# A hybrid decoder layer on eight cores: the stages of the next tile's front half are split, and two of them move to two tiles ahead

## The chip, the cores and the metric

The kernel runs on all 8 cores of one Trainium2 chip, each with its own share of the batch and with the same program; no core talks to another. The metric is the device time of the slowest core in microseconds. The engines are called PE (matmul), DVE (vector), ACT (scalar), POOL (general) and SP, which here only issues DMAs. Each engine works off its own list of instructions in the order in which the program emits them, and waits on semaphores.

## The reference, cut to what matters

```python
h = rmsnorm(x, w_norm1)
q, f, i, g | q', k', v', g' = split(h @ w_in)          # 8 x 512 columns
# HGRN2 group, 4 heads: f = lb + (1-lb)*sigmoid(.), k = 1-f
S_t = diag(f_t) S_{t-1} + k_t i_t^T;   o_t = S_t^T q_t
oa = rmsnorm_head(o) * silu(g)
# retention group, 4 heads: rotary on q', k', fixed decay gamma_h
S_t = gamma S_{t-1} + k'_t v'_t^T;     o_t = S_t^T q'_t
ob = groupnorm_head(o) * silu(g')
x = x + concat(oa, ob) @ w_out
x = x + conv_ffn(rmsnorm(x, w_norm2))                  # width-3 conv, silu gate, D_FF 2816
y = rmsnorm(x, w_norm_f)
```

Every core has one prompt of 2048 positions (16 tiles of 128 tokens, states carried from tile to tile) and 16 sample sequences of 8 positions with states of their own, packed into a seventeenth tile.

## The kernel before

The tiles are worked in two groups: tiles 0 to 7, then tiles 8 to 16 (tile 16 is the sample tile). For each group `phase1` (token mixing, L401) runs over all its tiles, then, behind a barrier, `phase2` (the conv FFN, L741). The change touches only `phase1`.

In `phase1` every tile has a front and a back, each a list of closures that emit instructions. The order in which the loop at L719 calls them is the order of the work on every engine; a small planner (`Prog`, L49) only adds semaphore waits from the reads and writes of named buffers. A PSUM bank is a buffer marked `excl` (L309), and L65 makes even a reader of a bank wait for earlier readers on other engines.

The front of a tile:
- **F1a** (L463): DMAs of X and of the rotary table (SP); ACT squares X with a sum, DVE scales the sum, POOL takes the power -1/2, ACT writes the normalized `xn`.
- **F1b** (L471): 8 PE transposes of `xn` into bank 0, one DVE product into `hT`.
- **F2** (L476): 64 PE matmuls (moving size 128) for f into bank 2 and q into bank 1; ACT tanh into `th`. Then for each of 4 heads: ACT `ff` and `kk`, DVE scan `Pc`, reciprocal, `qT`, `kT`, `khT`.
- **F3** (L504): 16 matmuls (moving size 512) for the rotary q and k into banks 3 and 0; 4 transposes of `khT` into bank 2, 4 ACT copies into `ktok`; 8 DVE products `rt`, 4 POOL sums into `qtok` and `ktok`.
- **F4** (L543): 32 matmuls into banks 1, 2, 3, 0; ACT copies (`vv`, `vvh`) and silu (`sg`); 8 transposes of `qtok` and `ktok` into bank 1, 8 ACT copies.

The back of a tile:
- **K1** (L580): 8 score matmuls into banks 4 and 5, 8 DVE mask products `scm`.
- **K2** (L593): 24 matmuls (outputs into banks 6 and 7, state updates into 4 and 5), 8 DVE updates of `S`, 8 POOL casts into `Sb`.
- **K3a** (L667): ACT square `sq` of banks 6 and 7, DVE sum of the same banks (L671), DVE sum of `sq` (L673), small DVE operations, a POOL power, then the DVE chain `og` (L684 to L687) with the gates.
- **K3b** (L689): 8 PE transposes of `og` into bank 4, 2 ACT copies into `ogT`.
- **K4** (L695): 16 matmuls into banks 5 and 6, 2 DVE additions to X.

`xn`, `hT`, `th`, `ff`, `kk`, `RR`, `st` and the rotary table have one buffer each; `qT`, `kT`, `ktok`, `vv`, `sg` and `Pc` have two, by the tile's parity. "Body i" below is pass i of the loop; it works the back of the group's tile i and the front of tile i+1.

Of the kernel before, what the change touches and what calls it, by code (L numbers as in the profile page):

```python
# [204 lines left out]
def build_program(dbg=None):  # L205
# [87 lines left out]
    identb = cbf[:, 0:128]  # L293
# [15 lines left out]
    bB = [Buf("B%d" % i, excl=True) for i in range(8)]  # L309

    def bank(i):
        return PS[:, i * 512:(i + 1) * 512]

    def bankb(i):
        return PSb16[:, i * 1024:(i + 1) * 1024]
# [4 lines left out]
    def tr(out, in_, ident, reads, writes):  # L320
        P.op("pe", lambda e: e.transpose(out=out, in_=in_, identity=ident), reads, writes)  # L321

    def act(out, in_, func, reads, writes, scale=None, bias=None, accum=None):
        kw = {}
        if scale is not None:
            kw["scale"] = scale
        if bias is not None:
            kw["bias"] = bias
        if accum is not None:
            kw["accum_out"] = accum  # L330
        P.op("act", lambda e: e.activation(out=out, in_=in_, func=func, **kw), reads, writes)  # L331
# [13 lines left out]
    def cp(eng, out, in_, reads, writes):  # L345
        if eng == "act":
            P.op("act", lambda e: e.activation(out=out, in_=in_, func=AF.Copy), reads, writes)  # L347
        else:
            P.op(eng, lambda e: e.tensor_copy(out=out, in_=in_), reads, writes)  # L349
# [51 lines left out]
    def phase1(tiles):  # L401
        ntl = len(tiles)
# [16 lines left out]
        khT = mem.alloc("khT", [128, 4, 128], BF16); bkhT = [Buf("khT%d" % h) for h in range(4)]  # L419
# [10 lines left out]
        kT = [mem.alloc("kT", [128, 8, 128], BF16) for _ in range(2)]  # L430
        bkT = [[Buf("kT") for h in range(8)] for p in range(2)]
        ktok = [mem.alloc("ktok", [128, 8, 128], BF16) for _ in range(2)]
        bktok = [[Buf("ktok") for h in range(8)] for p in range(2)]
# [22 lines left out]
        def front(idx):  # L456
            slot, gi = tiles[idx]
            p = idx % 2
# [14 lines left out]
                    tr(bankb(0)[:, k * 128:(k + 1) * 128], xn[:, k * 128:(k + 1) * 128], identb, [bxn, bcbf], [bB[0]])  # L473
                tt("dve", hT[:], bankb(0)[:, 0:1024].rearrange("p (k t) -> p k t", k=8), wn1b, ALU.mult, [bB[0], bsmall], [bhT])

            def F2():  # L476
                for c in (4, 5, 6, 7, 0, 1, 2, 3):
                    bk_ = 1 if c < 4 else 2
                    hh = c % 4
                    for k in range(8):  # L480
                        mm(bank(bk_)[:, hh * 128:(hh + 1) * 128], Win[:, k, c * 128:(c + 1) * 128], hT[:, k, :],
                           k == 0, k == 7, [bWin, bhT], [bB[bk_]])
                act(th[:].rearrange("p h t -> p (h t)"), bank(2)[:, 0:512], AF.Tanh, [bB[2]], [bth], scale=0.5)
                nseg = 16 if samp else 1
                seglen = 128 // nseg
                for h in range(4):
                    qa = bank(1)[:, h * 128:(h + 1) * 128]
                    act(ff[:], th[:, h, :], AF.Identity, [bth, bcst], [bff], scale=c1[:, h:h + 1], bias=c0[:, h:h + 1])
                    act(kk[:], th[:, h, :], AF.Identity, [bth, bcst], [bkk], scale=nc1[:, h:h + 1], bias=c1[:, h:h + 1])
                    for sgi in range(nseg):  # L490
                        a, b_ = sgi * seglen, (sgi + 1) * seglen
                        P.op("dve", (lambda a, b_, h: lambda e: e.tensor_tensor_scan(  # L492
                            out=Pc[p][:, h, a:b_], data0=ff[:, a:b_], data1=zeros[:, a:b_], initial=1.0,
                            op0=ALU.mult, op1=ALU.add))(a, b_, h), [bff, bzeros], [bPc[p][h]])
                    P.op("dve", (lambda h: lambda e: e.reciprocal(out=RR[:], in_=Pc[p][:, h, :]))(h), [bPc[p][h]], [bRR])
                    tt("dve", qT[p][:, h, :], qa, Pc[p][:, h, :], ALU.mult, [bB[1], bPc[p][h]], [bqT[p][h]])
                    tt("dve", kT[p][:, h, :], kk[:], RR[:], ALU.mult, [bkk, bRR], [bkT[p][h]])
                    if gi == 0:
                        tt("dve", q32[:, h, :], qa, Pc[p][:, h, :], ALU.mult, [bB[1], bPc[p][h]], [bq32[h]])
                        tt("dve", k32[:, h, :], kk[:], RR[:], ALU.mult, [bkk, bRR], [bk32[h]])  # L500
                    if not samp:
                        ts("dve", khT[:, h, :], kT[p][:, h, :], Pc[p][:, h, 127:128], None, ALU.mult, None, [bkT[p][h], bPc[p][h]], [bkhT[h]])

            def F3():  # L504
                for (c0_, bk_) in [(2048, 3), (2560, 0)]:
                    for k in range(8):
                        mm(bank(bk_)[:, 0:512], hT[:, k, :], Win[:, k, c0_:c0_ + 512], k == 0, k == 7, [bWin, bhT], [bB[bk_]])
                for h in range(4):
                    if samp:
                        tr(bankb(2)[:, h * 128:(h + 1) * 128], kT[p][:, h, :], identb, [bkT[p][h], bcbf], [bB[2]])  # L510
                    else:
                        tr(bankb(2)[:, h * 128:(h + 1) * 128], khT[:, h, :], identb, [bkhT[h], bcbf], [bB[2]])
                for h in range(4):
                    cp("act", ktok[p][:, h, :], bankb(2)[:, h * 128:(h + 1) * 128], [bB[2]], [bktok[p][h]])
                for (bk_, ci, si_, isq) in [(3, 0, 1, True), (0, 2, 3, False)]:
                    src = bank(bk_)[:, 0:512].rearrange("p (h d) -> p h d", h=4)
                    x1 = src[:, :, 0:64]
                    x2 = src[:, :, 64:128]
                    cs = rp[:, ci, :].rearrange("p (h d) -> p h d", h=4)
                    sn = rp[:, si_, :].rearrange("p (h d) -> p h d", h=4)  # L520
                    ro = 0 if isq else 4
                    tv = [rt[ro + i][:].rearrange("p (h d) -> p h d", h=4) for i in range(4)]
                    if isq:
                        d1, d2, bdst = qtok[:, :, 0:64], qtok[:, :, 64:128], [bqtok]
                    else:
                        d1, d2, bdst = ktok[p][:, 4:8, 0:64], ktok[p][:, 4:8, 64:128], bktok[p][4:8]
                    tt("dve", tv[0], x1, cs, ALU.mult, [bB[bk_], brope[p]], [brt[ro]])
                    tt("dve", tv[1], x2, sn, ALU.mult, [bB[bk_], brope[p]], [brt[ro + 1]])
                    tt("dve", tv[2], x1, sn, ALU.mult, [bB[bk_], brope[p]], [brt[ro + 2]])
                    tt("dve", tv[3], x2, cs, ALU.mult, [bB[bk_], brope[p]], [brt[ro + 3]])  # L530
                    tt("pool", d1, tv[0], tv[1], ALU.subtract, [brt[ro], brt[ro + 1]], bdst)
                    tt("pool", d2, tv[2], tv[3], ALU.add, [brt[ro + 2], brt[ro + 3]], bdst)
                    if gi == 0:
                        tf = [rtf[i][:].rearrange("p (h d) -> p h d", h=4) for i in range(4)]
                        dst32, bd32 = (q32tok, bq32tok) if isq else (k32tok, bk32tok)
                        tt("dve", tf[0], x1, cs, ALU.mult, [bB[bk_], brope[p]], [brtf[0]])
                        tt("dve", tf[1], x2, sn, ALU.mult, [bB[bk_], brope[p]], [brtf[1]])
                        tt("dve", tf[2], x1, sn, ALU.mult, [bB[bk_], brope[p]], [brtf[2]])
                        tt("dve", tf[3], x2, cs, ALU.mult, [bB[bk_], brope[p]], [brtf[3]])
                        tt("dve", dst32[:, :, 0:64], tf[0], tf[1], ALU.subtract, [brtf[0], brtf[1]], [bd32])  # L540
                        tt("dve", dst32[:, :, 64:128], tf[2], tf[3], ALU.add, [brtf[2], brtf[3]], [bd32])
# [26 lines left out]
                        cp("dve", q32[:, 4 + h, :], bank(2)[:, h * 128:(h + 1) * 128], [bB[2]], [bq32[4 + h]])  # L568
                        cp("dve", k32[:, 4 + h, :], bank(3)[:, h * 128:(h + 1) * 128], [bB[3]], [bk32[4 + h]])

            return [F1a, F1b, F2, F3, F4]

        def back(idx):
            slot, gi = tiles[idx]
# [136 lines left out]
        P.op("pool", lambda e: e.memset(mem_mv[:, 44:48], 0.0), [], [bmv])  # L711
        fronts = [front(i) for i in range(ntl)]
        backs = [back(i) for i in range(ntl)]
        for c in fronts[0]:
            c()
        if ntl > 1:
            fronts[1][0]()
        ck(2)
        for idx in range(ntl):  # L719
            K1, K2, K3a, K3b, K4 = backs[idx]  # L720
            nf = fronts[idx + 1] if idx + 1 < ntl else None
            if nf:
                nf[1]()
            K1()
            if nf:
                nf[2]()
            K2()
            if nf:
                nf[3]()
            K3a()  # L730
            if nf:
                nf[4]()
            K3b()
            if idx + 2 < ntl:
                fronts[idx + 2][0]()
            K4()
            if idx == ntl - 2 or ntl == 1:
                load_wfi(0)
                pref["wfi"] = True
# [273 lines left out]
```

How the kernel before makes its waits and increments, by code:

```python
                def body(eng):  # L134
# [6 lines left out]
                            if not d.inc:  # L141
                                continue
                            if d.eng == e and e in ("pe", "sp") and not op.dma:
                                continue
                            k = ("e", d.eng)
                            if k not in need or need[k][1] < d.incval:
                                need[k] = (esem[d.eng], d.incval)
                        for k, (s, v) in need.items():
                            if waited.get(k, 0) >= v:
                                continue
                            eng.wait_ge(s, v)
                            waited[k] = v
                        ins = op.fn(eng)
                        if op.dma:
                            ins.then_inc(dsem[op.dmasem.sem], 16)
                        elif op.inc:
                            ins.then_inc(esem[e], 1)
                    if e == "sp":
                        for b in dma_bufs:
                            eng.wait_ge(dsem[b.sem], b.semcnt)
                        for e2 in ENGS:
                            if e2 == "sp":
                                continue
                            tot = sum(1 for o in ops[e2] if o.inc and not o.dma)
                            if tot:
                                eng.wait_ge(esem[e2], tot)
```

## Time and profile before

| | us |
|---|---|
| median of 2 runs | 1699.61 (1697.4 to 1701.81) |
| the profiled execution's own time | 1718.09 |
| span of its slowest core (core 2) | 1716.6 |
| span of the fastest core (core 1) | 1676.4 |
| PE busy / DVE busy / ACT busy / POOL busy | 1122.6 / 896.8 / 582.0 / 392.9 |
| share of the chain that ended last: PE / DVE / waiting for nothing shown / DMA | 45% / 19% / 10% / 10% |
| issue to landing, X / rotary table, median | 5.4 / 3.8 |

All rows are of core 2 of the profiled execution; times are microseconds from the span's start. A row of the timeline that ends in x8 merges 8 instructions; in brackets stands how long the engine had been idle and what ended that. L340, L331 and L318 are the lines of helpers that record every tensor operation, activation and matmul, so operations are told apart by their tiles. The bodies of `phase1` with a next tile lie between 111 and 359 us and between 816 and 1112 us.

### The profile page before, as it was taken

Reading aid. Unit: us, or ns where it says so; the run is one execution under the profiler, and the core shown is the slowest. Engines: PE = TensorE matmul, PEld = TensorE weight load, DVE = VectorE, ACT = ScalarE, POOL = GpSimd, SP = SyncE. Lnnn points to the kernel's source line nnn. Section 1 sums busy time; section 2 is a strip of 40 time slices with the busy share of each in tenths; the row PEclk is TensorE's granted clock in tenths of the full one; section 3 lists DMA queues with packets and bytes.
Section 4 is the critical chain, followed back from the end, with each engine's and each line's share of the span. In section 5 each row is a group of like instructions: output and inputs, shape, how many; then the busy total and the mean of one; then the engine's idle time right before and its main releaser. Section 6 shows DMA issues by size and latency. Waiting matters only on the chain.

```text
span 1716.6 us, 23114 instructions; the slowest of 8 cores (1676.4 to 1716.6 us)
## 1 busy us (share of the span) xinstructions
PE 1122.6 (65%) x6132; PEld 552.9 (32%) x6132; DVE 896.8 (52%) x1929; ACT 582.0 (34%) x1368; POOL 392.9 (23%) x1167
## 2 busy tenths in 40 slices
PE   0276776744699699805776677524346889749986
PEld 0143343322333234304433344211123333313433
DVE  0165566634447186603666556646334455428754
ACT  0033433424414054302444333203233232615435
POOL 1011111232215153400122111300012222404422
PEclk9988888877777699956788877655567777959988
DMA  9810000093000911495001000297440000191110
GB/s 163 125 50 26 25 26 25 13 154 62 0 1 7 163 34 50 79 200 101 26 25 50 25 25 14 54 185 204 118 68 1 1 1 1 29 172 21 50 50 23
DMA packets 69280, 104.97 MB, mean 61 GB/s; under 512 B 3608, under 2 KB 37784, under 8 KB 69152
## 3 DMA queue, kind: packets, MB, share of 16 engines
q0 software_dynamic: 25312, 55.58, 21.2%
q1 hardware_dynamic: 43840, 47.92, 8.8%
q8 instruction: 52, 0.85, 0.2%
q14 instruction: 76, 0.62, 0.1%
HBM read 140.47 MB, written 18.59 MB: 93 GB/s over the span
## 4 chain that ended last, share of the span: by engine, by line
PE 45%; DVE 19%; issue 10%; DMA 10%; ACT 6%; another core or an unknown queue 5%; POOL 4%; DVEq 1%; SPq 0%; ACTq 0%; POOLq 0%
PE ps L318 42%; DMA RA_wfi<-w_fi 4%; PE ps L321 4%; DVE og L340 3%; DVE rt L340 2%; DVE cc L343 2%; DVE Pc L492 2%; ACT xn L331 2%; DMA Sin<-sr 2%; POOL mv L340 1%; DMA nhs<-Sin 1%; ACT ogT L331 1%; DMA X<-x 1%; DVE mv L673 1%
## 5 line engine op out<-in xcount | busy, mean ns | idle before, releaser
L318 PE MATMUL ps<-h2T,RA_wfi 128*128 128x512 bf16 (+1 forms) x1760 | 385.3, 383 | 38.3 <-DMA RA_wfi<-w_fi 21.6
L343 DVE SCALAR_TENSOR_TENSOR cc<-ps,convw,cc 128x511 f32<-128x511 f32 x352 | 259.3, 747 | 114.1 <-ACT carry L347 63.9
L331 ACT ACTIVATE cc<-ps,convw 128x512 f32<-128x512 f32 (+1 forms) x220 | 155.8, 713 | 300.9 <-PE ps L318 281.2
L318 PEld LDWEIGHTS ps<-h2T,RA_wfi 128*128 128x128 bf16 x1760 | 170.9, 106 | 247.2 <-issue 162.9
L318 PE MATMUL ps<-Wfo,actT 128*128 128x512 bf16 x748 | 197.1, 428 | 28.4 <-DVE actT L340 28.4
L318 PE MATMUL ps<-RA_win,hT 128*128 128x512 bf16 x816 | 215.1, 428 | 0.0
L340 DVE TENSOR_TENSOR X<-ps,X 128x512 f32<-128x512 f32 x102 | 70.4, 691 | 177.8 <-PE ps L318 151.3
L340 POOL TENSOR_TENSOR cc<-cc,hl 128x2 f32<-128x2 f32 x352 | 87.2, 248 | 323.9 <-DVE cc L343 297.6
L318 PE MATMUL ps<-hT,RA_win 128*128 128x128 bf16 x1088 | 71.5, 233 | 94.3 <-DMA RA_win<-w_in 78.0
L318 PEld LDWEIGHTS ps<-Wfo,actT 128*128 128x128 bf16 x748 | 79.3, 107 | 144.0 <-issue 109.3
L318 PEld LDWEIGHTS ps<-RA_win,hT 128*128 128x128 bf16 x816 | 86.4, 108 | 112.6 <-issue 64.7
L321 PE MATMUL ps<-cbf,xn 128*128 128x128 bf16 x272 | 29.4, 275 | 138.7 <-ACT xn L331 138.7
L318 PE MATMUL ps<-Wout,ogT 128*128 128x512 bf16 x272 | 98.2, 540 | 29.1 <-ACT ogT L331 25.6
L335 POOL TENSOR_SCALAR hl<-carry,convw 128x2 f32<-128x2 f32 x352 | 107.7, 306 | 29.4 <-POOL hl L335 29.2
L492 DVE TENSOR_TENSOR_SCAN Pc<-ff,zeros 128x128 f32<-128x128 f32 (+1 forms) x128 | 38.0, 297 | 123.7 <-ACT ff L331 116.9
L349 POOL CAST Sb<-S 128x128 bf16<-128x128 f32 x128 | 32.6, 296 | 303.1 <-PE ps L321 275.1
L331 ACT ACTIVATE xn<-X 128x1024 bf16<-128x1024 f32 x51 | 53.9, 1057 | 137.2 <-DVE X L340 84.3
L318 PEld LDWEIGHTS ps<-hT,RA_win 128*128 128x128 bf16 x1088 | 69.0, 105 | 96.9 <-issue 96.9
L340 POOL TENSOR_TENSOR st<-st,cst 128x1 f32<-128x1 f32 x51 | 28.1, 552 | 261.3 <-DVE st L337 261.2
L331 ACT ACTIVATE th<-ps 128x512 f32<-128x512 f32 x17 | 10.2, 598 | 190.7 <-PE ps L318 190.7
L321 PEld LDWEIGHTS ps<-cbf,xn 128*128 128x128 bf16 x272 | 23.4, 123 | 149.5 <-issue 147.4
L331 ACT ACTIVATE sgl<-cc 128x512 bf16<-128x512 f32 (+1 forms) x110 | 62.1, 565 | 25.5 <-POOL cc L340 25.5
(119 smaller groups left out, 1422.7 us busy)
## 6 DMA issues: line engine op xcount, KB each, us to landing
RA_wfi<-w_fi POOLq DMA_DIRECT2D x64, 352.0 KB, 19.7
RA_win<-w_in POOLq DMA_DIRECT2D x8, 2048.0 KB, 46.7
Wfo<-w_fo POOLq DMA_DIRECT2D x4, 2816.0 KB, 27.5
X<-x SPq DMA_DIRECT2D x17, 512.0 KB, 5.4
rope<-rope SPq DMA_DIRECT2D x17, 512.0 KB, 3.8
y<-yb SPq DMA_DIRECT2D x17, 512.0 KB, 2.6
Wout<-w_out POOLq DMA_DIRECT2D x2, 2048.0 KB, 63.2
Sin<-sh SPq DMA_DIRECT2D x16, 256.0 KB, 3.0
```

Of the source, the lines that this page charges most:

```text
L318: P.op("pe", lambda e: e.matmul(out, lhsT=lhsT, rhs=rhs, start=start, stop=stop), reads, writes)
L321: P.op("pe", lambda e: e.transpose(out=out, in_=in_, identity=ident), reads, writes)
L331: P.op("act", lambda e: e.activation(out=out, in_=in_, func=func, **kw), reads, writes)
L335: P.op(eng, lambda e: e.tensor_scalar(out=out, in0=in0, scalar1=s1, scalar2=None, op0=op0), reads, writes)
L340: P.op(eng, lambda e: e.tensor_tensor(out=out, in0=in0, in1=in1, op=op), reads, writes)
L343: P.op("dve", lambda e: e.scalar_tensor_tensor(out=out, in0=in0, scalar=scalar, in1=in1, op0=op0, op1=op1), reads, writes)
L349: P.op(eng, lambda e: e.tensor_copy(out=out, in_=in_), reads, writes)
L492: P.op("dve", (lambda a, b_, h: lambda e: e.tensor_tensor_scan(out=Pc[p][:, h, a:b_], data0=ff[:, a:b_], data1=zeros[:, a:b_], initial=1.0 ...
L673: P.op("dve", lambda e: e.tensor_reduce(out=mv[:, 8:16], in_=sq[:].rearrange("p (h d) -> p h d", h=8), axis=mybir.AxisListType.X, op=ALU.a ...
```

## The change

F2 is cut in two: F2m (the matmuls and the tanh) and F2e (all the rest). The `khT` transposes and their copies leave F3 and become F3t, which uses bank 3 and is called after F4. The loop now takes F1a, F1b and F2m from tile i+2 in body i; F2e, F3, F4 and F3t stay with tile i+1. No buffer is added, and the arithmetic is the same.

```diff
-            def F2():
+            def F2m():
                 for c in (4, 5, 6, 7, 0, 1, 2, 3):
...
                 act(th[:].rearrange("p h t -> p (h t)"), bank(2)[:, 0:512], AF.Tanh, [bB[2]], [bth], scale=0.5)
+
+            def F2e():
                 nseg = 16 if samp else 1
...
             def F3():
...
-                for h in range(4):
-                    if samp:
-                        tr(bankb(2)[:, h * 128:(h + 1) * 128], kT[p][:, h, :], identb, [bkT[p][h], bcbf], [bB[2]])
-                    else:
-                        tr(bankb(2)[:, h * 128:(h + 1) * 128], khT[:, h, :], identb, [bkhT[h], bcbf], [bB[2]])
-                for h in range(4):
-                    cp("act", ktok[p][:, h, :], bankb(2)[:, h * 128:(h + 1) * 128], [bB[2]], [bktok[p][h]])
...
-            return [F1a, F1b, F2, F3, F4]
+            def F3t():
+                for h in range(4):
+                    if samp:
+                        tr(bankb(3)[:, h * 128:(h + 1) * 128], kT[p][:, h, :], identb, [bkT[p][h], bcbf], [bB[3]])
+                    else:
+                        tr(bankb(3)[:, h * 128:(h + 1) * 128], khT[:, h, :], identb, [bkhT[h], bcbf], [bB[3]])
+                for h in range(4):
+                    cp("act", ktok[p][:, h, :], bankb(3)[:, h * 128:(h + 1) * 128], [bB[3]], [bktok[p][h]])
+
+            return [F1a, F1b, F2m, F2e, F3, F4, F3t]
...
-        for c in fronts[0]:
-            c()
+        F1a_, F1b_, F2m_, F2e_, F3_, F4_, F3t_ = range(7)
+        f0 = fronts[0]
+        for j in (F1a_, F1b_, F2m_, F2e_, F3_, F4_, F3t_):
+            f0[j]()
         if ntl > 1:
-            fronts[1][0]()
+            fronts[1][F1a_]()
+            fronts[1][F1b_]()
+            fronts[1][F2m_]()
...
         for idx in range(ntl):
             K1, K2, K3a, K3b, K4 = backs[idx]
             nf = fronts[idx + 1] if idx + 1 < ntl else None
-            if nf:
-                nf[1]()
+            nn = fronts[idx + 2] if idx + 2 < ntl else None
             K1()
             if nf:
-                nf[2]()
+                nf[F2e_]()
             K2()
             if nf:
-                nf[3]()
+                nf[F3_]()
+            if nn:
+                nn[F1a_]()
             K3a()
             if nf:
-                nf[4]()
+                nf[F4_]()
+                nf[F3t_]()
+            if nn:
+                nn[F1b_]()
+                nn[F2m_]()
             K3b()
-            if idx + 2 < ntl:
-                fronts[idx + 2][0]()
             K4()
```

## Rows read from the trace of the kernel before

**Rows 1.** Busy time by engine in one body, core 2; columns named in first line.
```profile
core 2: us, PE busy (x) PEld busy (x) DVE busy (x) ACT busy (x) POOL busy (x), PEclk, DMA share, GB/s
...
215.00:250.20 35.20, 25.81 (x192) 14.37 (x189) 22.49 (x60) 14.33 (x35) 6.91 (x14) 0.85 0.10 31
```
**Rows 2.** Chain of waits, body 2; columns: start us, us, what.
```profile
215.10 1.21 DVE hT L340
...
216.44 4.75 PE ps L318 x82
...
241.92 0.62 PE ps L321 x8
...
244.23 5.29 PE ps L318 x16
```
**Rows 3.** Timeline of DVE: first scan of bodies; columns: start, us, engine, operation [idle before].
```profile
111.43 0.42 DVE L492 TENSOR_TENSOR_SCAN Pc<-ff,zeros 128x128 f32<-128x128 f32 x1 [2.23 <-ACT ff L331]
...
219.83 0.42 DVE L492 TENSOR_TENSOR_SCAN Pc<-ff,zeros 128x128 f32<-128x128 f32 x1 [1.95 <-ACT ff L331]
...
255.04 0.42 DVE L492 TENSOR_TENSOR_SCAN Pc<-ff,zeros 128x128 f32<-128x128 f32 x1 [1.95 <-ACT ff L331]
...
326.96 0.42 DVE L492 TENSOR_TENSOR_SCAN Pc<-ff,zeros 128x128 f32<-128x128 f32 x1 [1.95 <-ACT ff L331]
...
816.57 0.42 DVE L492 TENSOR_TENSOR_SCAN Pc<-ff,zeros 128x128 f32<-128x128 f32 x1 [3.11 <-ACT ff L331]
...
1071.92 4.34 DVE L492 TENSOR_TENSOR_SCAN Pc<-ff,zeros 128x8 f32<-128x8 f32 x16 [2.27 <-ACT ff L331]
```
**Rows 4.** Timeline of DVE, body 2: rotary products, reductions, gated output.
```profile
230.25 2.73 DVE L340 TENSOR_TENSOR rt<-ps,rope 128x256 bf16<-128x256 f32 x8
...
232.90 1.21 DVE L671 TENSOR_REDUCE mv<-ps 128x8 f32<-128x1024 f32 x1
...
234.21 1.22 DVE L673 TENSOR_REDUCE mv<-sq 128x8 f32<-128x1024 f32 x1
...
240.82 0.95 DVE L340 TENSOR_TENSOR og<-og,sg 128x512 bf16<-128x512 bf16 x2
```
**Rows 5.** Timeline of ACT, body 2.
```profile
226.09 0.49 ACT L331 ACTIVATE kk<-th,cst 128x128 f32<-128x128 f32 x1 [0.96 <-DVE kT L340]
...
229.66 1.05 ACT L331 ACTIVATE sq<-ps 128x1024 f32<-128x1024 f32 x1
...
243.99 1.05 ACT L331 ACTIVATE xn<-X 128x1024 bf16<-128x1024 f32 x1
...
246.22 1.15 ACT L331 ACTIVATE xn<-X,st 128x1024 bf16<-128x1024 f32 x1 [1.09 <-POOL st L340]
```
**Rows 6.** Timeline of POOL, body 2.
```profile
232.58 1.48 POOL L340 TENSOR_TENSOR ktok<-rt,rt 128x256 bf16<-128x256 bf16 x2
...
245.53 0.54 POOL L340 TENSOR_TENSOR st<-st,cst 128x1 f32<-128x1 f32 x1 [7.21 <-DVE st L337]
```
**Rows 7.** Timeline of PE: F2, F3, F4 of body 2, two cold starts, slowest K4.
```profile
74.20 5.04 PE L318 MATMUL ps<-hT,RA_win 128*128 128x128 bf16 x64 [61.24 <-DMA RA_win<-w_in]
...
216.44 3.73 PE L318 MATMUL ps<-hT,RA_win 128*128 128x128 bf16 x64 [1.25 <-DVE hT L340]
...
221.35 3.62 PE L318 MATMUL ps<-RA_win,hT 128*128 128x512 bf16 x16
...
228.71 9.69 PE L318 MATMUL ps<-RA_win,hT 128*128 128x512 bf16 x32
...
781.36 6.50 PE L318 MATMUL ps<-hT,RA_win 128*128 128x128 bf16 x64 [16.76 <-DMA RA_win<-w_in]
...
985.76 6.66 PE L318 MATMUL ps<-Wout,ogT 128*128 128x512 bf16 x16 [1.71 <-ACT ogT L331]
```
**Rows 8.** Granted clock (PEclk) of K4's first part, body 2, columns as in Rows 1.
```profile
244.20:246.90 2.70, 2.67 (x7) 1.02 (x8) 0.15 (x1) 1.61 (x3) 0.54 (x1) 0.51 0.00 0
```
**Rows 9.** Timeline of PE and DVE, where K4, scores and scm follow directly.
```profile
351.71 6.15 PE L318 MATMUL ps<-Wout,ogT 128*128 128x512 bf16 x16 [1.71 <-ACT ogT L331]
...
358.64 1.66 DVE L340 TENSOR_TENSOR scm<-ps,cbf 128x128 bf16<-128x128 f32 x8
```

## The prediction

> **What bounds the kernel now.** I read the page first: no engine is above two thirds of the span, so the question is which waits follow each other. The busy times of one steady body say the same: of its 35.2 us PE works 25.8, DVE 22.5, ACT 14.3 and POOL 6.9 [rows 1]. The chain of waits then shows a loop through DVE and PE. From a body's first scan to the end of its `og` products DVE is almost always at work (21.94 us, 219.83 to 241.77) [rows 3, 4]; from there to the next body's first scan DVE waits on PE and ACT: 2.46 us to the start of K4 (transposes at 241.92, then `ogT`), 5.29 us of K4 and 5.52 us for F1b, `hT`, the first half of F2, tanh and `ff` [rows 2, 3]. The sum is 35.21, the distance of two first scans (219.83 and 255.04). What the change can win lies in those 13.3 us; what it can lose, too.
>
> First scans at 111.43 and 326.96 bound six such periods in group one, those at 816.57 and 1071.92 seven in group two [rows 3]: 215.5 + 255.4 = 470.9 us, 36.2 us each. Only these 13 periods get work for two tiles ahead.
>
> **The change, part by part.** I follow one period of the new order from its first scan, called 0, with durations of body 2.
>
> F2m(i+1) and its tanh lie one body earlier, so F2e can start on DVE without them. In their place K1(i) and `scm`(i) stand before the first scan. Up to the end of `rt` DVE does the same work in the same order: end at 232.98 - 219.83 = 13.15 [rows 4].
>
> *F1a moves in front of K3a.* It issues two DMAs, two ACT passes over X, one tiny DVE operation and one POOL power. The DMAs cost nothing: no other DMA stands between their old and new place on SP, the table waited for the same `rt` before, and 3.8 us to land is covered by a whole body. The first ACT pass falls into idle time after the last `kk` (226.09) [rows 5]. The second is the trouble. The DVE scaling stands behind `S` and `rt`; the POOL power stands behind the `ktok` sums, which end at 234.06 [rows 6]; it takes 0.54, the second ACT pass follows 0.15 later and takes 1.15 [rows 5, 6], so it ends at 235.90. Only then can ACT, in its order, do `sq`: 1.05, to 236.95, where it began at 229.66 before [rows 5]. And not only the sum of `sq` waits for it, but the sum of the bank itself (L671) too, since a bank makes a reader wait for readers on other engines. With 0.1 for the way to DVE it starts at 237.05 instead of 232.90 [rows 4]: **4.15 us of new stall** in each period. Bounds: 0, should the whole normalization find room beside `rt`, and 4.15, as POOL's order is fixed; I take 4.15. Queued behind `sq` on ACT are F4's copies, which the gates and bank 1 wait for. The waiting PE loses nothing by it: F4 may start when the last `qT` has read bank 1, at the latest when `khT` freed it before (228.71), lasts 9.69 [rows 7], and the products with the gates now come at 240.82 + 4.15 = 244.97, over 6 us behind F4's end. The end of `og` is at 21.94 + 4.15 = 26.1.
>
> *F1b and F2m now stand before K3b.* `hT` comes behind `og` on DVE, and PE may not take the `og` transposes until the 64 matmuls that need `hT` are through. `hT` to PE is 1.34 us (215.10 to 216.44) [rows 2]: F2m starts at 27.4. Its length depends on the clock. At 216.44 it took 3.73, after a pause of 1.25; after long pauses it took 5.04 and 6.50 [rows 7]. Here PE has only transposes between F4's end, near 18.6, and 27.4. I take 5.04, ends 3.73 and 6.50: F2m ends at 32.5. Before, half of F2 was on the path and the scores and `scm` lay beside the rest.
>
> *K3b, K4, K1, `scm`.* Transposes to K4's start is 2.31 (241.92 to 244.23) [rows 2]: 34.8. K4 took 5.29 there, and its first 2.7 us had a granted clock of 0.51, the lower level of 1.2 GHz, after 5.4 us with eight transposes and two pauses [rows 2, 8]. After F2m the pause is 2.3 us, nearer to the 1.25 behind which F2 ran at 3.73; sixteen such matmuls at full clock are F3's 3.62 [rows 7]. I take 3.62, ends 3.62 and 6.66 [rows 7]: 38.4. From K4's end over the addition to X to the first `scm` is 0.78 (351.71 + 6.15 to 358.64), and `scm` takes 1.66 [rows 9]. The next scan starts at 38.4 + 0.78 + 1.66 = **40.9**.
>
> *F3t.* The `khT` transposes no longer hold F4 back. That is worth under 1 us on PE, which has room there; the four copies go behind `sg` on ACT and must be done before tanh, with some 5 us of slack before F2m. Counted as nothing; if the slack went, the copies' own time, under 1 us, would be the price.
>
> *Ends of a group.* Before the first scan of each group, from `hT` on, the new order has 1.34 + 5.04 + 0.45 + 1.66 = 8.5 us (0.45 for the scores is an estimate: 8 of the 64 matmuls of F2, 3.73 / 8), the old had 4.73 (215.10 to 219.83): 3.8 for each group, together 7.6. The body before a group's last has no tile two ahead and no new stall, and its joint already was K4, scores, `scm`: no change. The weight load for the FFN starts behind F4 and keeps its distance to the end.
>
> **The sum.** 13 x 40.9 = 531.7; less 470.9 is 60.8; with 7.6 it is 68 us. Against the profiled execution's own 1718.1 that is 1786; it lies 18.5 above the median of the runs shown (1699.6), from which I count: **1768 us**, 4% slower.
>
> **Rivals.**
> - *Full clock on both.* F2m 3.73 and K4 3.62 give 39.6, 43.9 us over the periods and 5 at the ends: 1749. For it: F4, F3t, F1b and F2m stand together. Against: `hT` parts them. The Trainium skill, "Perfetto Trace Analysis", Matmul Optimizations, says that PE scales power with utilization, so matmuls should be issued back to back in batches; by it the grouping would give this rival. The trace agrees that K4 is slow after a pause (0.51) [rows 8], and speaks against its being reached, by the 8 us between F4 and F2m.
> - *Low clock on both.* F2m 6.50, K4 6.66: 45.4, or 119 us plus 11: 1829. For it: both lengths occur [rows 7]. Against: the short pause before K4.
> - *No stall at `sq`.* 40.9 - 4.15 = 36.75: 7 us plus 8, so 1715, within 2%. It needs the second ACT pass over before 232.9; POOL's `ktok` end at 234.06 [rows 6] is against it.
> - *Faster: the og transposes don't wait for F2m.* If `hT` is made while POOL works on the power in K3a, F2m runs beside `og`, and the end of `og` leads straight to K4. With no stall the period is 21.94 + 2.46 + 5.29 + 0.78 + 1.66 = 32.1: 13 x 32.1 - 470.9 = -54, so 1646. It decides where the new stall and the wait for F2m together take under 1.5 us a period (33.6 is the 2% line). Against: `hT` is emitted behind all of K3a on DVE. The Trainium skill, "TensorE: Matmul & The Clock Gate", Part 2, step by step, says that only weight loads are pulled ahead and matmuls stay in program order; by it this rival is out on PE too. In the trace the PE rows stand in emitted order.
> - *It doesn't do what it says.* F2m does run a body earlier, but no buffer is added, so nothing more than F2m can run ahead; that is in the sum.
>
> **How the numbers follow.** Forecast 0.50; full clock 0.17; low clock 0.13; no stall 0.11; faster 0.05; the rest, 0.04, on the slow side from waits I have not seen. A change of 2% (34 us) is about what a measurement tells from none. Slower by over 2%: 0.50 + 0.17 + 0.13 + 0.04 = 0.84; within 2%: 0.11; faster: 0.05. The range takes in the first two cases and low clock on one of the two blocks (K4 at 5.29 and F2m at 6.50 make 44.0, or 1813): 1730 to 1820.
>
> **What would show it.** Step by step in the new trace: distances of first scans of 40 to 42 us; DVE idle some 4 us before L671, released by ACT's `sq`, and `sq` directly behind the second `xn` pass; PE idle some 8 us less its transposes before F2m, released by `hT`; F2m near 5 us and K4 under 4; `scm` right behind the last addition to X. I am wrong if L671 follows `rt` without a gap, if the `og` transposes run before F2m, or if the periods stay below 37 us.

## The result and the profile after

The changed kernel is slower: 1787.8 us median (11 runs) against 1710.3 us for the kernel before on the same chips (10 runs), a ratio of 1.0413 with a 95% interval of 1.0365 to 1.0461. That ratio is below the one of the two medians because it, like every ratio below, leaves out executions in which the cores of one die ran at a lower granted clock and longer; one profile comes from such an execution, that of the run with K3b ahead of F2m, and is read on core 1, on the die that was not slowed. The forecast was 1768 against 1699.6, a ratio of 1.040. The medians of the kernel before differ by 2% between the sets of runs told below (1684 to 1716 us), so each kernel is compared with the kernel before by its ratio within a set.

The page shows at a glance that no work was added: PE 1129.9 us busy after 1122.6, DVE 894.0 after 896.8. The span of the slowest core grew by 58 us all the same.

```profile
span 1774.7 us, 23033 instructions; the slowest of 8 cores (1739.0 to 1774.7 us)
...
PE 1129.9 (64%) x6132; PEld 572.4 (32%) x6132; DVE 894.0 (50%) x1929; ACT 574.3 (32%) x1368; POOL 391.1 (22%) x1167
```

The timeline of DVE, first scans of the first and last of the periods counted before, and of one in the middle (core 1, the slowest; columns as in [rows 3]):

```profile
109.76 0.41 DVE L494 TENSOR_TENSOR_SCAN Pc<-ff,zeros 128x128 f32<-128x128 f32 x1
...
240.01 0.41 DVE L494 TENSOR_TENSOR_SCAN Pc<-ff,zeros 128x128 f32<-128x128 f32 x1
...
281.72 0.41 DVE L494 TENSOR_TENSOR_SCAN Pc<-ff,zeros 128x128 f32<-128x128 f32 x1
...
364.23 0.41 DVE L494 TENSOR_TENSOR_SCAN Pc<-ff,zeros 128x128 f32<-128x128 f32 x1
...
856.44 0.41 DVE L494 TENSOR_TENSOR_SCAN Pc<-ff,zeros 128x128 f32<-128x128 f32 x1
...
1142.75 4.33 DVE L494 TENSOR_TENSOR_SCAN Pc<-ff,zeros 128x8 f32<-128x8 f32 x16
```

Six periods in group one take 254.5 us (42.4 each), seven in group two 286.3 (40.9 each): 540.8 us where it was 470.9 [rows 3], 69.9 more. The scans no longer wait for ACT's `ff`: DVE comes to them straight from `scm`. At the two starts of a group (first scan of the front to the first scan counted) 10.2 us were added: 38.5 and 34.5 us after 32.5 and 30.3. The span grew by 22 us less than these two sums: in this one execution the first scan came 7.7 us sooner (it waits for the first weights), the stretch from group one's last scan to group two's first took 1.6 us less, and from the last scan counted to the end it took 12.7 us less. Most of that lies in the weight loads and in the FFN, which the change doesn't touch; why they took less is not shown. Over the eight cores of the same two executions the periods grew by 66.7 us in the mean (468.3 to 535.0) and the starts by 7.7, and the spans by 61; 1.0413 on 1699.6 makes 70.

The body from 240.01, DVE, ACT and POOL, to set against [rows 4 to 6]:

```profile
250.41 2.73 DVE L340 TENSOR_TENSOR rt<-ps,rope 128x256 bf16<-128x256 f32 x8
253.07 0.14 DVE L337 TENSOR_SCALAR st<-st 128x1 f32<-128x1 f32 x1
257.03 1.22 DVE L675 TENSOR_REDUCE mv<-ps 128x8 f32<-128x1024 f32 x1 [3.83 <-ACT sq L331]
...
264.96 0.95 DVE L340 TENSOR_TENSOR og<-og,sg 128x512 bf16<-128x512 bf16 x2
265.83 1.22 DVE L340 TENSOR_TENSOR hT<-ps,small 128x1024 bf16<-128x1024 bf16 x1
```

```profile
246.66 1.04 ACT L331 ACTIVATE xn<-X 128x1024 bf16<-128x1024 f32 x1
...
254.87 1.15 ACT L331 ACTIVATE xn<-X,st 128x1024 bf16<-128x1024 f32 x1 [7.08 <-POOL st L340]
255.93 1.00 ACT L331 ACTIVATE sq<-ps 128x1024 f32<-128x1024 f32 x1
```

```profile
252.75 1.47 POOL L340 TENSOR_TENSOR ktok<-rt,rt 128x256 bf16<-128x256 bf16 x2
254.18 0.55 POOL L340 TENSOR_TENSOR st<-st,cst 128x1 f32<-128x1 f32 x1
```

Read them from the bottom. The first ACT pass (246.66) finds idle time, but its result is scaled on DVE at 253.07, behind `rt`. POOL ends `ktok` at 254.22, and the power of tile i+2 starts right behind it, at 254.18. ACT has been idle for 7.08 us when the power is there, writes `xn`, and only then `sq`. DVE is idle for 3.83 us ahead of L675 (the L671 of before), released by `sq`. The same 3.82 to 3.94 us stands ahead of L675 in all 13 bodies with a tile two ahead, and no idle time in the others with a prompt tile.

PE in the same body, to set against [rows 2, 7 and 9]:

```profile
248.21 8.87 PE L318 MATMUL ps<-RA_win,hT 128*128 128x512 bf16 x32 [2.95 <-DVE qT L340]
...
260.49 0.61 PE L321 MATMUL ps<-cbf,xn 128*128 128x128 bf16 x8
267.19 6.39 PE L318 MATMUL ps<-hT,RA_win 128*128 128x128 bf16 x64 [6.09 <-DVE hT L340]
273.42 0.61 PE L321 MATMUL ps<-cbf,og 128*128 128x128 bf16 x8
...
275.74 3.61 PE L318 MATMUL ps<-Wout,ogT 128*128 128x512 bf16 x16 [1.71 <-ACT ogT L331]
279.19 0.61 PE L318 MATMUL ps<-qT,kT 128*128 128x128 bf16 x8
```

F4 waits 2.95 us for the last `qT`, which reads bank 1, and no longer for `khT`. Between F1b and F2m PE is idle for 6.09 us, released by `hT`. The `og` transposes wait behind F2m until 273.42, 7.5 us after `og` is done at 265.91. The windows of PE's clock over these stretches (columns as in [rows 1]; PEclk is third from the end) show F2m starting at the lower level, 1.2 GHz, and K4 wholly at the upper:

```profile
260.40:267.10 6.70, 0.61 (x8) 0.46 (x8) 4.23 (x8) 1.99 (x12) 1.65 (x1) 0.66 0.00 0
267.10:270.60 3.50, 3.41 (x33) 3.44 (x34) 0.00 (x0) 0.00 (x0) 0.00 (x0) 0.50 0.00 0
270.60:273.50 2.90, 2.90 (x36) 2.90 (x35) 0.00 (x0) 0.60 (x1) 0.00 (x0) 0.62 0.02 6
...
275.80:280.00 4.20, 4.00 (x24) 1.93 (x23) 1.17 (x2) 0.56 (x2) 0.00 (x0) 1.00 0.00 0
```

### The profile page after: what moved, and what is told of

It is laid out like the page before. It is cut to its first block, busy times and chain, and to the rows that moved or that the text cites. A ratio compares the mean times of both kernels' runs of the same rounds, so it can differ in the third digit from the quotient of the medians.

```text
span 1774.7 us, 23033 instructions; the slowest of 8 cores (1739.0 to 1774.7 us)
## 1 busy us (share of the span) xinstructions
PE 1129.9 (64%) x6132; PEld 572.4 (32%) x6132; DVE 894.0 (50%) x1929; ACT 574.3 (32%) x1368; POOL 391.1 (22%) x1167
## 4 chain that ended last, share of the span: by engine, by line
PE 47%; DVE 17%; issue 10%; DMA 9%; ACT 7%; POOL 4%; another core or an unknown queue 4%; DVEq 1%; SPq 0%; ACTq 0%; POOLq 0%
PE ps L318 44%; DMA RA_wfi<-w_fi 4%; PE ps L321 3%; DVE og L340 2%; ACT xn L331 2%; DVE cc L343 2%; DVE Pc L494 2%; DVE scm L340 1%; POOL mv L340 1%; DMA Sin<-sr 1%; ACT ogT L331 1%; DMA nhs<-Sin 1%; DVE mv L677 1%; DVE mv L675 1%
## 5 line engine op out<-in xcount | busy, mean ns | idle before, releaser
L318 PE MATMUL ps<-h2T,RA_wfi 128*128 128x512 bf16 (+1 forms) x1760 | 374.7, 377 | 33.6 <-DMA RA_wfi<-w_fi 19.2
L318 PE MATMUL ps<-RA_win,hT 128*128 128x512 bf16 x816 | 226.3, 445 | 76.7 <-DVE qT L340 72.1
L318 PE MATMUL ps<-Wfo,actT 128*128 128x512 bf16 x748 | 192.2, 420 | 31.6 <-DVE actT L340 31.6
L318 PE MATMUL ps<-hT,RA_win 128*128 128x128 bf16 x1088 | 100.0, 280 | 154.4 <-DVE hT L340 84.9
L318 PEld LDWEIGHTS ps<-hT,RA_win 128*128 128x128 bf16 x1088 | 97.5, 131 | 157.3 <-issue 157.3
L318 PE MATMUL ps<-Wout,ogT 128*128 128x512 bf16 x272 | 74.4, 436 | 29.1 <-ACT ogT L331 25.6
L331 ACT ACTIVATE xn<-X,st 128x1024 bf16<-128x1024 f32 x34 | 39.0, 1147 | 142.9 <-POOL st L340 140.0
L331 ACT ACTIVATE th<-ps 128x512 f32<-128x512 f32 x17 | 10.2, 597 | 204.8 <-PE ps L318 204.8
L340 POOL TENSOR_TENSOR mv<-mv,cst 128x8 f32<-128x8 f32 x17 | 28.0, 1648 | 199.7 <-DVE mv L340 199.7
```

The lines of the kernel that those rows point to most:

```text
L318: P.op("pe", lambda e: e.matmul(out, lhsT=lhsT, rhs=rhs, start=start, stop=stop), reads, writes)
L340: P.op(eng, lambda e: e.tensor_tensor(out=out, in0=in0, in1=in1, op=op), reads, writes)
```

## The experiments

"Periods" below are the same 13 distances of first scans. Each kernel but the first is an edit of the changed kernel. There are three sets of runs: the stall alone, the stall out, K3b ahead of F2m and F3t undone share one (the kernel before 1715.7 us), 12 matmuls, both repairs, `hT` ahead of `og` and scores early another (1702.2), 24 matmuls and the last kernel a third (1684.0). The comments in the diffs were added here, and `...` marks what is left out.

**The stall alone, put into the kernel before.**

```diff
             if nf:
                 nf[3]()
+            if idx + 2 < ntl:
+                fronts[idx + 2][0]()
             K3a()
...
             K3b()
-            if idx + 2 < ntl:
-                fronts[idx + 2][0]()
             K4()
```

> The kernel before, with one move alone: F1a of tile i+2 is called ahead of K3a and no longer ahead of K4. F2, F1b and K3b keep their places. Theory A (the second xn pass holds up sq, and sq the sum of the bank at L671): DVE idles about 4.1 us before L671 in each of 13 periods, released by ACT's sq, so 13 x 4.15 = 54 us, a ratio of 1.03 to the kernel before. Theory B (the loss of the change comes from F2m and the clock alone, the xn pass finds cover): no idle time before L671, ratio 1.00.

Measured: ratio 1.0297 (1.0171 to 1.0423), periods 527.9 us, 57 more than before. DVE and ACT of one body:

```profile
248.09 2.73 DVE L340 TENSOR_TENSOR rt<-ps,rope 128x256 bf16<-128x256 f32 x8
250.74 0.14 DVE L337 TENSOR_SCALAR st<-st 128x1 f32<-128x1 f32 x1
254.72 1.22 DVE L671 TENSOR_REDUCE mv<-ps 128x8 f32<-128x1024 f32 x1 [3.84 <-ACT sq L331]
```

```profile
252.56 1.15 ACT L331 ACTIVATE xn<-X,st 128x1024 bf16<-128x1024 f32 x1 [3.92 <-POOL st L340]
253.62 1.00 ACT L331 ACTIVATE sq<-ps 128x1024 f32<-128x1024 f32 x1
```

The same idle time (3.84 us, released by `sq`) stands in a kernel in which F2 and K3b are where they were. Theory B is out: one early call, adding no work, costs 3% (1.7 to 4.2%).

**The stall taken out of the changed kernel.**

```diff
             if nn:
-                nn[F1a_]()
+                nn[F1r_]()          # the DMA of the rotary table alone
             K3a()
...
             K3b()
+            if idx + 3 < ntl:
+                fronts[idx + 3][F1a_]()
             K4()
```

> The changed kernel, with F1a of a tile (all but the DMA of the rotary table) called one body earlier still, ahead of K4, where ACT and POOL are idle. Theory A: L671's counterpart follows rt at once, periods fall by 4.1 us from about 41.5 to 37.4, so 53 us of the 70 come back: ratio about 1.01 to the kernel before. Theory B: under 10 us come back, ratio 1.035 or more. Should the shorter pause ahead of F2m also keep the clock up, another 1 to 2 us a period go, ratio 1.00.

Measured: ratio 1.0139 (1.0087 to 1.0190), periods 487.8 us, 53 less than the changed kernel, 4.1 each, and no idle time ahead of the sum. The 4.1 is a mean of two unlike groups: 5.0 in group one, where the changed kernel had some slow bodies, and 3.2 in group two, which is the stall of 3.8 less F2m's longer time there (6.0 to 6.6 us after 5.4 to 5.6). So the shorter pause ahead of F2m (3.9 to 5.5 us) gave no clock back; in group two it cost some. What is left, 17 us, is the price of the order of F2m, K3b, K4, K1 and `scm`.

**K3b ahead of F2m.**

```diff
             if nn:
                 nn[F1b_]()
-                nn[F2m_]()
             K3b()
+            if nn:
+                nn[F2m_]()
             K4()
```

> The changed kernel, with K3b called between F1b and F2m, not behind F2m. Theory A (what stands between the end of og and K4 is a sum of hT, F2m, the og transposes and ogT, because PE works in emitted order): ogT is now written beside F2m and the 2.3 us from the og transposes to K4 leave each of 13 periods, 30 us, ratio about 1.024. Theory B (F2m's length and the stall at sq are all of it): ratio stays at 1.04.

Measured: ratio 1.0309 (1.0119 to 1.0499), too wide to tell 1.024 from 1.04. The profile tells more. On core 1 the periods sum to 501.2 us, 39.6 less than the changed kernel. The part around the move:

```profile
212.16 1.22 DVE L340 TENSOR_TENSOR hT<-ps,small 128x1024 bf16<-128x1024 bf16 x1
212.39 1.01 PE L321 MATMUL ps<-cbf,og 128*128 128x128 bf16 x8 [5.07 <-DVE og L340]
...
213.50 1.47 ACT L331 ACTIVATE ogT<-ps,small 128x512 bf16<-128x512 bf16 x2 [4.97 <-PE ps L321]
213.52 5.04 PE L318 MATMUL ps<-hT,RA_win 128*128 128x128 bf16 x64
...
218.39 4.37 PE L318 MATMUL ps<-Wout,ogT 128*128 128x512 bf16 x16
```

The transposes go while `hT` is made, `ogT` is written beside F2m, and K4 follows F2m at once. 2.3 us a period make 30 of the 39.6; the rest goes with a shorter F2m, 4.6 to 6.1 us in the whole rows here where it was 5.4 to 6.7; why it is shorter was not tested.

**F3t undone.** The `khT` transposes and copies stand in F3 again, in bank 2, and F3t is empty:

```diff
             def F3():
...
+                for h in range(4):
+                    if samp:
+                        tr(bankb(2)[:, h * 128:(h + 1) * 128], kT[p][:, h, :], identb, [bkT[p][h], bcbf], [bB[2]])
+                    else:
+                        tr(bankb(2)[:, h * 128:(h + 1) * 128], khT[:, h, :], identb, [bkhT[h], bcbf], [bB[2]])
+                for h in range(4):
+                    cp("act", ktok[p][:, h, :], bankb(2)[:, h * 128:(h + 1) * 128], [bB[2]], [bktok[p][h]])
...
             def F3t():
+                pass
```

> The changed kernel, with the khT transposes and copies back inside F3, in bank 2. Theory A: F4 starts 0.3 to 0.8 us later on PE, where there is room, so the ratio stays at 1.04 within its interval. Rival: F3t matters, because its copies stand ahead of tanh or because F4 starts earlier; then the ratio moves by more than 0.005 either way.

Measured: ratio 1.0412 (1.0325 to 1.0499) against 1.0413, periods 536.1 against 540.8 us. The cores of the changed kernel alone differ more than that (530 to 541 us). This part of the change is worth nothing that shows, within an interval of 0.9% either way.

**PE's pause filled, 12 matmuls.** They write bank 2 from the identity and a weight, and nobody reads the result.

```diff
             if nn:
                 nn[F1b_]()
+                for k in range(12):
+                    mm(bank(2)[:, 0:512], identb, Wout[:, k % 8, 0:512], True, True, [bcbf, bWout], [bB[2]])
                 nn[F2m_]()
```

> The changed kernel plus 12 matmuls of moving size 512 behind F1b in each body with a tile two ahead; they write bank 2 from constants and nobody reads it, so only PE's pause ahead of F2m is filled. Theory A (F2m is 5.4 to 6.7 us long because PE's clock is low when it starts): F2m goes down to 3.7 us, the period by 1.5 to 2.5 us, and 20 to 30 us of the 70 come back: ratio about 1.027. Rival (F2m is long for another reason, or the matmuls run late and hold F2m up): F2m stays above 5 us, ratio 1.04 or more.

Measured: ratio 1.0402 (1.0336 to 1.0469), periods 536.8 us. The forecast failed, and three bodies of the same run say why. Timeline of PE, fill and F2m:

```profile
262.40 3.71 PE L318 MATMUL ps<-Wout,cbf 128*128 128x512 bf16 x12
268.29 3.73 PE L318 MATMUL ps<-hT,RA_win 128*128 128x128 bf16 x64 [2.18 <-DVE hT L340]
...
348.02 3.73 PE L318 MATMUL ps<-hT,RA_win 128*128 128x128 bf16 x64 [3.69 <-DVE hT L340]
...
912.86 2.75 PE L318 MATMUL ps<-Wout,cbf 128*128 128x512 bf16 x12
919.67 5.35 PE L318 MATMUL ps<-hT,RA_win 128*128 128x128 bf16 x64 [4.06 <-DVE hT L340]
```

In the first the fill ran late and slowly, left a pause of 2.18 us, and F2m took 3.73. In the last it ran fast, was over 4.06 us ahead of `hT`, and F2m took 5.35; in eight of the thirteen bodies the pause was 3.7 to 4.1 us and F2m took 5.35 or 5.36. But the length of the pause isn't all of it: in the second F2m took 3.73 behind a pause of 3.69, and in the first three bodies of group one 6.5 to 6.7 behind 3.1 to 3.4. The fill left PE idle for 3 to 4 us in twelve of thirteen bodies, so the run didn't test what it was made for. That led to the next.

**PE's pause filled, 24 matmuls** (the same edit with `range(24)`).

> The changed kernel with 24 instead of 12 of the matmuls behind F1b that nobody reads. In the run with 12 they were over 4.06 us ahead of F2m in most bodies, which then took 5.35 us, and 2.18 us ahead of it in one, where it took 3.73. Theory A (F2m's length is the clock left by PE's pause): with 24 the pause is near 1.5 us in every body, F2m takes 3.73, the period falls by 1.6 us to about 39.1, 21 us less than with 12: ratio 1.027. Rival (the long F2m has another reason): F2m stays at 5.3, ratio 1.04.

Measured: ratio 1.0271 (1.0245 to 1.0296), periods 508.9 us, 27.9 less than with 12.

```profile
930.14 3.73 PE L318 MATMUL ps<-hT,RA_win 128*128 128x128 bf16 x64 [1.10 <-DVE hT L340]
```

```profile
930.14:933.80 3.66, 3.66 (x66) 3.66 (x67) 0.00 (x0) 0.60 (x1) 0.00 (x0) 1.00 0.02 4
```

F2m is 3.73 us in all 13 rows of the periods, here at a granted clock of 1.00, and the kernel with 24 useless matmuls more in each of 13 bodies is 1.4% faster than the one without (1.0271 / 1.0413, from two sets of runs; the intervals don't meet). So F2m's surplus over 3.73 is the lower clock level in part of it, mostly at its start, and matmuls ahead of it hold the upper one. In group two, where K4 took 3.61 in both kernels, this is 1.75 us a period (286.3 to 274.1 us); with the slow K4 of a few bodies of group one, 32 us leave the periods. The Trainium skill, "Perfetto Trace Analysis", Matmul Optimizations, asks for matmuls back to back in batches since PE's power follows its use. This pair of runs agrees, and shows that a batch in the program is none on the engine when a wait for another engine parts it.

**Both repairs.** F1a one body earlier, and K3b between F1b and F2m.

> The changed kernel with both repairs: F1a one body earlier and K3b between F1b and F2m. Theory A (the two prices add, since one lies ahead of og and the other behind it): 540.8 - 53 - 33 = 455 us in the 13 periods against 470.9 before, with some 8 us more at the groups' starts a ratio of 0.995. Rival (they overlap, the shorter body only shows the next wait): ratio 1.01 as with F1a early alone.

Measured: ratio 0.9955 (0.9925 to 0.9985), periods 446.8 us. The two prices add: 540.8 less the 53.0 and the 39.6 of the single repairs is 448.2. F2m took 4.9 to 5.4 us here behind a pause of only 0.3 to 0.5; ahead of that PE had only transposes and a longer pause, and F2m began at the lower level:

```profile
938.67 0.61 PE L321 MATMUL ps<-cbf,og 128*128 128x128 bf16 x8 [3.68 <-DVE og L340]
939.80 5.11 PE L318 MATMUL ps<-hT,RA_win 128*128 128x128 bf16 x64 [0.53 <-DVE hT L340]
```

```profile
939.80:942.40 2.60, 2.60 (x25) 2.60 (x26) 0.00 (x0) 0.94 (x2) 0.00 (x0) 0.50 0.00 0
```

Against the run with F1a early alone it is 1.8% and 41 us of periods, so K3b's place does matter, which the ratio of the run with that move alone was too wide to say. With both, the order is 24 us better in the periods than before; 10 us are lost again at the groups' starts (38.5 and 34.7 us).

**`hT` ahead of `og`.** On top of F1a early: a second `hT`; F1b in bank 4 and between the halves of F4; K3a cut behind POOL's power; F2m behind F3t.

```diff
             K3a()                    # up to POOL's power
             if nf:
                 nf[F4_]()            # now the first 16 matmuls and their copies
+            if nn:
+                nn[F1b_]()           # bank 4, hT[p]
+            K3a2()                   # the rest, from L684 on
+            if nf:
+                nf[F4b_]()
                 nf[F3t_]()
             if nn:
-                nn[F1b_]()
                 nn[F2m_]()
             K3b()
+            if idx + 3 < ntl:
+                fronts[idx + 3][F1a_]()
```

> A version that should beat both: F1a early, a second hT buffer, F1b into bank 4 in the middle of F4, hT made while DVE waits for POOL's power in K3a, F2m directly behind F4 and F3t and so beside og. Theory A (what the change lacked is hT ahead of og): F2m runs near 3.7 us at full clock beside og, nothing stands between the og transposes and K4, period 21.9 + 2.5 + 3.6 to 5.3 + 0.8 + 1.7 = 30.5 to 32.2, so 397 to 419 us against 470.9: ratio 0.96 to 0.97. Rival (F4's end or ACT's copies hold F2m and so K3b back): period 35 or more, ratio 0.99 or more.

Measured: ratio 0.9708 (0.9653 to 0.9763), periods 411.3 us; 30.4 to 30.9 in group two, 33.9 in the first four of group one, where F2m took 4.37 us at a granted clock of 0.81 and K4 5.7; on four of the eight cores those bodies had no such loss (30.7 us a period in the mean of group one). The timeline around the move, DVE and PE:

```profile
911.06 1.23 DVE L340 TENSOR_TENSOR og<-ps,mv 128x1024 bf16<-128x1024 f32 x1
911.06 3.74 PE L318 MATMUL ps<-hTalias,RA_win 128*128 128x128 bf16 x64
...
914.63 0.61 PE L321 MATMUL ps<-cbf,og 128*128 128x128 bf16 x8
...
916.95 3.61 PE L318 MATMUL ps<-Wout,ogT 128*128 128x512 bf16 x16 [1.71 <-ACT ogT L331]
```

F2m now runs at 3.74 us beside `og`, and the transposes follow `og` directly. This is what the change wanted. It needed a buffer and a place for `hT` that doesn't lie behind `og`.

**Scores early.** On top of that: K1 and `scm` of the next tile ahead of K3b (banks 0 and 5), K4 in banks 6 and 7, the additions to X behind the second head of the next F2e.

> The kernel of the run before with K1 and scm of the next tile called ahead of K3b (banks 0 and 5), K4 moved to banks 6 and 7, and the additions to X called behind the second head of the next F2e. Theory A (DVE waits only because K4, K1 and scm follow each other): DVE goes from og to scm to the next scan without waiting for K4, period 25 to 28 us, 13 x (36.2 - 26.5) = 126 us less: ratio about 0.93. Rival (PE becomes the bound, at some 26 to 30 us of work a period): period 29 to 31, ratio 0.95 to 0.96.

Measured: ratio 0.9605 (0.9558 to 0.9653), periods 397.7 us (30.6 each). The size was that of the rival, but its reason was not: PE was busy for 23.5 us of a body of 30.4, and the waits of this run, over six periods of group two, name two new ones (columns: who waited for whom, us in total, times, longest).

```profile
PE ps L318 <- DVE X L340: 30.9, 6, 5.2
...
DVE Pc L503 <- ACT ff L331: 14.8, 6, 2.5
```

**The two waits taken away.** The additions to X behind the first head; the two ACT passes of F1a, in the body of its tile i+2 again, apart: one behind K2, one behind `sq`.

> The kernel with K1 and scm early, with two moves: the additions to X behind the first head of F2e and not the second, and the first ACT pass of F1a behind K2, the second behind sq, so neither stands ahead of ff. In the run before PE waited 5.2 us a period for the additions to X (K2 needs banks 6 and 7), and DVE 2.5 us for ff. Theory A (these two waits set that kernel's period of 30.4): period 27.5 to 28.5, 13 x 2.4 = 31 us less, ratio 0.94. Rival (PE's own work, 23.7 us busy at a clock of 0.89, is the bound): period stays at 30, ratio 0.96.

Measured: ratio 0.9371 (0.9329 to 0.9413), periods 346.1 us, 26.6 each. One body of it in a window (columns as in [rows 1]):

```profile
835.96:862.67 26.71, 21.72 (x190) 13.03 (x188) 22.55 (x59) 13.94 (x36) 6.83 (x14) 1.00 0.14 41
```

PE is at the upper clock throughout and does in 21.7 us what took 25.8 [rows 1]; DVE, 22.6 of 26.7 us busy, now works for 84% of the body. This version beats both kernels, by 6.3% and 10%.

## Why the prediction was right

The forecast was 68 us on 1699.6; the ratio measured makes it 70. The mechanism was right in each part, but that the total hits to 2 us is partly luck: the terms that the forecast adds up came to 80 us on the core read here and to 74 in the mean of the eight cores, not 68, and parts counted as unchanged took less in the same execution. By its steps:

- **The stall at `sq`**: 4.15 us forecast. L675 starts 17.02 us behind the first scan (257.03 - 240.01), and L671 started at 13.07 [rows 3, 4]: 3.95. Taking it out brought back 4.1 us a period (3.2 in group two, as F2m grew there), putting it in alone cost 57 us, where 54 were forecast. Right, by both experiments. The rival without the stall is out.
- **`hT` behind `og`, PE waiting for it**: 1.34 forecast, 1.36 measured (265.83 to 267.19). Right.
- **F2m at 5.04**: too short. It took 5.4 to 6.7 us where its rows are whole, mostly 5.4 to 5.8 in group two. This is the mis-sized term. I had taken it from the start of tile 0 behind 61 us without work, as the nearest row, though the pause there was much longer; the other cold start [rows 7] gave 6.50, which I kept as the upper end.
- **Transposes to K4**: 2.31 forecast, 2.32 measured (273.42 to 275.74). Right, and K3b ahead of F2m won it back.
- **K4 at full clock**: 3.62 forecast, 3.61 measured in ten of the thirteen rows; 5.67, 5.67 and 4.36 in the first three bodies of group one. Right, mostly.
- **K4's end to the next scan**: 0.78 + 1.66 = 2.44 forecast; 281.72 - 279.35 = 2.37 measured. Right.
- **The period**: 40.9 forecast; 40.9 in group two, where errors cancel (F2m 0.3 to 0.5 too short in the sum, the stall 0.2 and the last step 0.1 too long, and the `og` transposes start 0.16 before F2m's row ends); 42.4 in group one, where two bodies took 44.2 and 44.4 with F2m at 6.66 and 6.63 and K4 at 5.67. The 9.1 us by which 540.8 passes the forecast 531.7 all lie in group one (254.5 less 6 x 40.9). That is near the rival of low clock on both (45.4), in two bodies of thirteen. On cores 4, 5 and 7 all thirteen K4 took 3.61, F2m at most 5.62, and the periods sum to 530 to 531 us.
- **The ends of a group**: 7.6 forecast, 10.2 measured. The sixteen score matmuls of tile 0 (in float32), which now stand between F2m and the first scan of group one, had no price in the sum, and F2m took 6.38 us there.
- **F3t at nothing**: right, within 0.9%.
- **The faster rival**: it was right in what it needed, and wrong that the change would give it. `hT` made while POOL works on the power, with nothing behind F2m, is the kernel with the early `hT`: 1646 forecast for the rival on 1699.6, a ratio of 0.968, and 0.971 measured. The rival's sum had K4 at 5.29 and nothing for the groups' starts; the kernel had K4 at 3.61 in most bodies and 8 us more at the starts.

One sentence of the prediction was wrong without harm: it had the products with the gates wait for F4's copies. The gates of K3a are those of tile i, written one body earlier; F4's copies serve tile i+1.

What isn't settled: why group one had the slower clock in the first bodies of the changed kernel. The trace shows it (F2m 6.38 and 6.66 us, K4 5.67); cores 4, 5 and 7 didn't have it in their periods, and no experiment was made for it.

## What to carry to other kernels

Moving a stage earlier in a software pipeline moves it ahead of something on every engine that it uses: list, for each of its instructions, what is then queued behind it, and which of those stands on the loop of waits; four small instructions of a normalization cost 3% here, because the last of them stood ahead of one ACT operation. A stage that is issued two tiles ahead but whose input buffer is filled behind the current tile's last step has not moved ahead at all; the buffer's fill has to move with it. Read the period of the loop, from one instruction to its next instance, as a sum of parts, and put it together anew for the new order: the parts of the trace before gave the periods of the changed kernel and of both repairs to 2% (531.7 for 540.8, 455 for 446.8). Such a sum knows only the waits that are in it: for the kernel with scores early it gave 25 to 28 us, and two new waits made it 30.6.

## What the runs showed of the hardware

- F2m, the same 64 matmuls, took 3.73 us at a granted clock of 1.00 all through and 5.1 to 6.7 us where part of it ran at 0.50, mostly its start. The pause right ahead of it doesn't tell which: 3.73 behind 1.10 us (24 matmuls) and behind 2.18 and 3.69 (12 matmuls), 5.36 behind 3.69 and 6.47 behind 3.05 (12 matmuls), 5.11 behind 0.53 (both repairs, with only transposes and a pause of 3.68 before that). Adding work to PE (24 matmuls of moving size 512, 5.1 us) ahead of it made the kernel 1.4% faster.
- A third value of the granted clock shows in some bodies, in one run and on one core: F2 of the kernel before took 4.36 us at 0.81 in four bodies of group two and 3.73 at 1.00 in three bodies between them.
- In the last kernel PE's busy time in a body fell from 25.8 to 21.7 us, with the same instructions, as the granted clock went from 0.85 [rows 1] to 1.00. The order was changed for DVE's sake, and the clock came with it.
